# An expert layer on one core: ranks of tokens spread over the partitions by a constant row, and a wait moved to the product that reads what it waits for

## The chip, the cores and the metric

The kernel runs on one core of a Trainium2 chip. What counts is the device time of one execution in microseconds. The kernel before took 1609.48 us, the median of three runs (1607.04 to 1609.98). The trace below is of one further execution, taken with the profiler.

## What is computed

One layer of a hybrid decoder over 512 tokens of width 1024: a mixer (gated delta rule heads and a gated linear recurrence), cross-attention to 256 memory rows, and a mixture of experts, with a norm ahead of each and a last one at the end. The change lies in the mixture of experts and in the few microseconds ahead of it:

```python
logits = xt @ w_router + b_router            # 512 tokens, 32 experts
top_logit, top_e = lax.top_k(logits, 4)      # four experts for each token
gate = softmax(top_logit)
# rows of one expert stand together, padded to blocks of 128
def expert_block(xblk, e):
    gt = minimum(xblk @ w_gate[e] + b_gate[e], 7)
    up = clip(xblk @ w_up[e] + b_up[e], -7, 7)
    hid = (up + 1) * (gt * sigmoid(1.702 * gt))
    return hid @ w_down[e] + b_down[e]
# out[token] += gate * row, for each row of each block
```

All data are float32. Each of the three matrices of an expert is 1024 x 1024, so an expert has 12 MB of weights.

## The kernel before

**The expert loop.** Each expert's tokens are cut into blocks. A block with more than 64 tokens is *big*: its rows lie on 128 partitions and it is computed with weights split into a high and a low part (ACT writes the high part in `hi`, DVE the low one in `lo`, L2215; PE multiplies in L1759, L1745 and L1799). A block with up to 64 tokens is *small*: its rows lie on 64 partitions, and the two halves of a row (512 columns each) lie on partitions 0 to 63 and 64 to 127; PE multiplies by the weights as they are (`columns`, L1813). The loop runs over pairs: in one turn `expert` does one big block and `half_block` one small block, each with an expert of its own. After the loop one big and one small block are left. The weights come through `ring`, three slots of one matrix, each loaded in two halves of 2048 KB. SP issues a half when its place is free: for a big block when `lo` has read it, for a small one when PE has (`s_used`).

**Row transfers.** POOL issues, for each block, an indirect gather of the tokens' rows from `hn_rows` (`xg` for big blocks, L658; `xg_s` for small ones, L676), a gather of their gates (L670), the bias rows (L711, L742) and an indirect scatter-add of the results into `acc_rows` (L703 for big, L780 for small). The index of each partition comes from two tables: `row_tab` and `tok_tab` in `tabs` for big blocks, one column for each expert and block; `row_tab_s` and `tok_tab_s` in `tab_s` for small ones, where a token's number is doubled and `half_i` (0 or 1) is added. A partition with no token holds the number `NOBODY`, which is out of bounds, and the transfer skips it.

**How a token gets its partition.** DVE counts a token's rank among those of its expert. One-hot rows say for each token which partition it takes: `oh_pos` compares the rank with `ef[:, 288:416]`, the numbers 0 to 127 in order (L616; POOL in L649 for 12 of 16, DVE in L2317 for the others), `oh_first` does it for the first block, whose rows PE picks by a product and not by a gather (L2297). PE multiplies `oh_pos` by `oh_blk` and gets the tables. So rank r of a block lies on partition r.

**The entry of the loop.** DVE ends the counting, writes the low part of weight chunk 3 (`lo(3, 4)`, L2352), then the low part of the first block's rows (`x_lo`), then `row_tab` and `tok_tab`. It waits until the residual rows have been sent (`acc_in`) and writes `row_tab_s` and `tok_tab_s` (L2368, L2369). POOL meanwhile clears buffers and builds `sel_s`, the picker that PE multiplies by `bias_s` to spread the small block's bias rows (L725 to L727). Then it waits for the small tables (L729), copies their lower 64 partitions onto the upper ones by a transfer (L730), sends the gates (L732), waits until the copy has landed and begins with `half_rows_in`. PE waits for `sel_s` once, ahead of the loop (L1857); it reads it in `expert` behind the transposes of `xg_s` (L1775) and of the first half of the hidden rows.

Of the kernel before, what the change touches and what calls it, by code (L numbers as in the profile page):

```python
# [20 lines left out]
ALU = mybir.AluOpType  # L21
# [5 lines left out]
I32 = mybir.dt.int32  # L27
U32 = mybir.dt.uint32

P = 128  # L30
# [4 lines left out]
def build_layer(nc, x, mem, norm_mix, w_in, dn_conv, dn_a_log, dn_dt_bias, dn_norm, rg_conv, rg_conv_b,  # L35
# [4 lines left out]
    NT = T // P  # L40
# [14 lines left out]
    HP = P // 2  # L55
# [17 lines left out]
    with ExitStack() as ctx:  # L73
# [19 lines left out]
        tab_s = sb("tab_s", [P, 512], I32)  # L93
# [31 lines left out]
        extra = sb("extra", [P, 8, T])  # L125
# [154 lines left out]
        sel_s_ready, SEL_S, tab_s_ready, TAB_S = sel_ready, 2, gexp_ready, 2  # L280
# [115 lines left out]
        sum_mm, SUM_MM = out_mm, 8  # L396
        sum_ready, SUM = h1_ready, 8
# [109 lines left out]
        def _(pool):  # L507
            chain = [0]

            def link(ins):  # L510
                chain[0] += 1
                ins.then_inc(pool_c, 1)
                pool.wait_ge(pool_c, chain[0])
# [106 lines left out]
            link(pool.iota(it_i[:, 419:420], pattern=[[0, 1]], base=1 - SLOTS, channel_multiplier=1))  # L620
            link(pool.tensor_copy(ef[:, 64:80], it_i[:, 64:80]))
# [26 lines left out]
            for j in range(N_POOL):  # L648
                pool.tensor_scalar(oh_pos[:, j], ef[:, 288:416], pos_f[:, j:j + 1], None, ALU.is_equal).then_inc(ohp_ready, 1)  # L649
# [79 lines left out]
            pool.wait_ge(tab_s_ready, TAB_S)  # L729
            pool.dma_start(tab_s[HP:P, 0:TAB_COLS], tab_s[0:HP, 0:TAB_COLS]).then_inc(tab_s_in, 16)  # L730
# [3 lines left out]
            pool.wait_ge(tab_s_in, 16)  # L734
# [558 lines left out]
        def _(pe):  # L1293
# [446 lines left out]
            def expert(b):  # L1740
# [38 lines left out]
                for h in range(2):  # L1779
                    pe.wait_ge(hid_ready, at(b, 2, h + 1))  # L1780
                    for k in range(4):
                        last = pe.transpose(quarters(2 + h)[:, k], hk[:, h, k], ident[:])
                    last.then_inc(hidt_done, 1)
                    if h == 0:
                        pe.wait_ge(bias_s_in, b[0] * 16 + 16)
                        for j in range(2):
                            last = pe.matmul(ps[:, j], sel_s[:, j], bias_s[:], start=True, stop=False)
                        last.then_inc(s_front, 1)
# [68 lines left out]
            pe.wait_ge(sel_s_ready, SEL_S)  # L1857
# [18 lines left out]
        def _(dve):  # L1876
            chain = [0]

            def link(ins):
                chain[0] += 1  # L1880
                ins.then_inc(dve_c, 1)
                dve.wait_ge(dve_c, chain[0])
# [329 lines left out]
            def lo(c, count):  # L2212

                dve.wait_ge(hi_ready, count)
                dve.tensor_tensor(split_w(c, 1), ring[:, (GM + c // KT) % 3, c % KT], split_w(c, 0), ALU.subtract).then_inc(lo_ready, 1)  # L2215
# [80 lines left out]
            for t in range(NT):  # L2296
                last = dve.tensor_scalar(oh_first[:, t], ef[:, 288:416], 1.0, extra[:, 5, 224 + t:225 + t], ALU.add, ALU.is_equal)  # L2297
# [17 lines left out]
            for j in range(NT * TOPK):  # L2315
                if j >= N_POOL:
                    dve.tensor_scalar(oh_pos[:, j], ef[:, 288:416], extra[:, 5, 176 + j:177 + j], None, ALU.is_equal)  # L2317
                dve.tensor_scalar(oh_blk[:, j], ef[:, 288:288 + E * CAP], blk_f[:, j:j + 1], ef[:, 64 + j:65 + j], ALU.is_equal, ALU.mult).then_inc(ohb_ready, 1)
# [33 lines left out]
            lo(3, 4)  # L2352
# [5 lines left out]
            dve.tensor_tensor(x_lo[:, 512:D], xt[:, 512:D], x_hi[:, 512:D], ALU.subtract).then_inc(xlo_ready, 1)  # L2358

# [7 lines left out]
            dve.wait_ge(acc_in, 16 * NT)  # L2367
            dve.tensor_copy(row_tab_s, row_tab)  # L2368
            dve.tensor_scalar(tok_tab_s, row_tab, 2, 1, ALU.arith_shift_right, ALU.arith_shift_left).then_inc(tab_s_ready, 1)  # L2369
# [144 lines left out]
```

## Time and profile before

| | us |
|---|---|
| median of three runs | 1609.48 |
| the profiled execution | 1609.93 |
| its span, first to last instruction | 1608.3 |

| engine | busy us | share of the span |
|---|---|---|
| PE (products) | 1495.6 | 93% |
| DVE | 949.9 | 59% |
| ACT | 796.7 | 50% |
| POOL | 468.7 | 29% |

The page gives the mean granted clock of PE as 0.976 and the mean rate of all transfers as 291 GB/s. Over its last two thirds the DMA engines are busy nine tenths or more in every slice. Read the tables with care: products are pipelined and their ends are modelled, so PE's 93% is not a share of its peak, and shares are means over stages with different limits. Below, the share of the DMA engines is the mean over the 16 engines of a core; as packets overlap a little, a stretch can print more than 1.

### The profile page before, as it was taken

The page shows a single profiled execution, that of the slowest core. Times are in us where ns is not written, and L with a number is a line of the kernel's source. Part 1 is how long each engine was busy: PE and PEld are TensorE (multiplying, and loading weights), DVE is VectorE, ACT ScalarE, POOL GpSimd, SP SyncE. Part 2 cuts the span into 40 slices and gives each one's busy share as a digit, 9 for nine tenths or more (in the row PEclk, how much of TensorE's full clock was granted, in tenths as well). Part 3 has the DMA queues.
Part 4 walks back from the last instruction along what each step waited for, and adds up shares of the span by engine and source line. Part 5 has one row for each costly group of instructions (what it writes and reads, how often), then busy time and mean ns, then how long its engine had stood idle before and what let it go on. Part 6 is the DMA issues. An engine that isn't in the chain of part 4 may idle for free.

```text
span 1608.3 us, 20688 instructions
## 1 busy us (share of the span) xinstructions
PE 1495.6 (93%) x7087; PEld 1034.9 (64%) x7087; DVE 949.9 (59%) x1112; ACT 796.7 (50%) x1004; POOL 468.7 (29%) x561
## 2 busy tenths in 40 slices
PE   8999899999999799999898999989989889898896
PEld 6778689687868667566475564654746647456472
DVE  5558886855347858457365473663835637457373
ACT  4554575555345447447265373552744626447252
POOL 4454462100003533133141331322313324133121
PEclk9999999999999899999999999999999999999998
DMA  7302200034032799999999999999999999999993
GB/s 274 132 18 100 105 1 8 20 125 189 0 116 109 288 344 419 414 417 420 416 404 412 392 408 405 391 419 393 408 401 384 424 377 412 391 385 418 391 380 149
DMA packets 54108, 468.73 MB, mean 291 GB/s; under 512 B 11519, under 2 KB 12672, under 8 KB 29490
## 3 DMA queue, kind: packets, MB, share of 16 engines
q1 hardware_dynamic: 43856, 451.22, 68.5%
q0 software_dynamic: 10016, 16.88, 4.4%
q8 instruction: 27, 0.44, 0.1%
q14 instruction: 15, 0.12, 0.0%
q10 hardware_dynamic: 194, 0.06, 0.0%
HBM read 456.52 MB, written 19.67 MB: 296 GB/s over the span
## 4 chain that ended last, share of the span: by engine, by line
PE 58%; DMA 22%; DVE 9%; ACT 6%; issue 4%; POOL 1%; SPq 0%; ACTq 0%; POOLq 0%; DVEq 0%
DMA ring<-in_w_up_dram 15%; PE ps L1813 12%; PE ps L1347 11%; PE ps L1799 11%; PE ps L1759 8%; DMA ring<-in_w_gate_dram 5%; PE ps L1520 5%; ACT wsp L1167 2%; PE ps L1745 2%; DMA extra<-in_b_down_dram 1%; DVE wf L1904 1%; DVE extra L2422 1%; PE ps L1454 1%; DVE extra L2424 1%; PE ps L1442 1%
## 5 line engine op out<-in xcount | busy, mean ns | idle before, releaser
L2215 DVE TENSOR_TENSOR wsp<-ring,wsp 128x1024 fp32r<-128x1024 f32 x256 | 300.5, 1219 | 119.8 <-ACT wsp L1244 98.0
L655 POOL TENSOR_TENSOR guard<-guard 1x1 f32<-1x1 f32 x173 | 83.1, 480 | 692.5 <-ACT y_s L1260 208.8
L1813 PE MATMUL ps<-ring,xs_t 128*64 128x512 f32 x1024 | 223.3, 594 | 0.0
L1759 PE MATMUL ps<-wsp,x_hi 128*128 128x512 f32 x576 | 173.0, 426 | 50.3 <-DVE wsp L2215 44.8
L1167 ACT ACTIVATE wsp<-ring 128x1024 fp32r<-128x1024 f32 x196 | 196.4, 1052 | 41.0 <-PE ps L1745 17.9
L1759 PEld LDWEIGHTS ps<-wsp,x_hi 128*128 128x128 f32 x576 | 118.4, 208 | 90.0 <-DVE wsp L2215 58.2
L1347 PE MATMUL ps<-act_hi,wf 128*128 128x512 f32 x512 | 165.3, 404 | 3.8 <-issue 2.1
L1813 PEld LDWEIGHTS ps<-ring,xs_t 128*64 128x64 f32 x1024 | 72.1, 137 | 142.7 <-issue 142.4
L2215 DVE TENSOR_TENSOR wsp_b<-ring,wsp_b 128x1024 fp32r<-128x1024 f32 x128 | 152.4, 1220 | 10.8 <-ACT wsp_b L1244 9.9
L1904 DVE TENSOR_TENSOR wf<-ring,wf 128x1024 fp32r<-128x1024 f32 x64 | 84.4, 1322 | 96.9 <-ACT wf L842 96.8
L842 ACT ACTIVATE wf<-ring 128x1024 fp32r<-128x1024 f32 x80 | 84.3, 1055 | 115.6 <-PE ps L1347 62.6
L1813 PE MATMUL ps<-ring,hs_t 128*64 128x512 f32 x512 | 115.6, 600 | 3.3 <-DMA ring<-in_w_down_dram 1.3
L1347 PEld LDWEIGHTS ps<-act_hi,wf 128*128 128x128 f32 x512 | 95.6, 188 | 31.5 <-issue 9.8
L2450 DVE TENSOR_TENSOR gs_s<-ps,gs_s 128x512 f32<-128x512 f32 x16 | 11.1, 691 | 176.3 <-ACT gs_s L1249 176.2
L1167 ACT ACTIVATE wsp_b<-ring 128x1024 fp32r<-128x1024 f32 x98 | 100.6, 1054 | 18.9 <-PE ps L1799 15.1
L1244 ACT ACTIVATE wsp<-ring 128x1024 fp32r<-128x1024 f32 x60 | 58.5, 1046 | 100.4 <-DMA ring<-in_w_gate_dram 100.4
L1347 PE MATMUL ps<-act_lo,wf 128*128 128x512 f32 x256 | 100.9, 394 | 0.0
L1759 PE MATMUL ps<-wsp,x_lo 128*128 128x512 f32 x288 | 96.9, 420 | 0.0
L1520 PE MATMUL ps<-wf,act_hi 128*128 128x512 f32 x256 | 83.0, 405 | 4.2 <-DVE wf L1904 3.3
L1813 PEld LDWEIGHTS ps<-ring,hs_t 128*64 128x64 f32 x512 | 35.9, 138 | 76.1 <-issue 66.8
L1237 ACT ACTIVATE extra<-ps,gate_sb 128x512 f32<-128x512 f32 x32 | 20.3, 684 | 110.0 <-PE ps L1799 110.0
L1254 ACT ACTIVATE hs_t<-ps 128x256 f32<-128x256 f32 x16 | 6.2, 385 | 132.7 <-PE ps L1834 132.7
(434 smaller groups left out, 2797.2 us busy)
## 6 DMA issues: line engine op xcount, KB each, us to landing
ring<-in_w_gate_dram SPq DMA_DIRECT2D x64, 2048.0 KB, 23.2
ring<-in_w_up_dram SPq DMA_DIRECT2D x64, 2048.0 KB, 25.5
ring<-in_w_down_dram SPq DMA_DIRECT2D x64, 2048.0 KB, 24.8
ring<-in_w_in_dram SPq DMA_DIRECT2D x6, 2048.0 KB, 11.8
ring<-in_w_ckv_dram SPq DMA_DIRECT2D x4, 2048.0 KB, 10.9
ring<-in_w_out_dram SPq DMA_DIRECT2D x2, 2048.0 KB, 9.9
ring<-in_w_cq_dram SPq DMA_DIRECT2D x2, 2048.0 KB, 10.1
ring<-in_w_co_dram SPq DMA_DIRECT2D x2, 2048.0 KB, 9.9
```

Source lines behind the costliest of these rows:

```text
L655: return pool.tensor_tensor(guard[:, i:i + 1], guard[:, 0:1], guard[:, 0:1], ALU.mult)
L842: act.activation(parts_of(f, 0), piece(f), ACT.Copy).then_inc(wfh_ready, 1)
L1167: act.activation(split_w(c, 0), ring[:, m, k], ACT.Copy).then_inc(hi_ready, 1)
L1244: act.activation(split_w(c, 0), ring[:, GM, c], ACT.Copy).then_inc(hi_ready, 1)
L1347: last = pe.matmul(o, parts_of(f, w)[:, k], a[:, k], start=(k == 0 and w == 0 and a is a_hi), stop=(k == KT - 1 and a is a_lo))
L1520: last = pe.matmul(ps[:, banks[b]], a[:, rows + kk, ts], parts_of(f, w)[:, kk], start=(first and kk == 0 and a is a_hi and w == 0), stop=( ...
L1745: o = pe.matmul(ps[:, bank + i], xp[:, c % KT * P:(c % KT + 1) * P], split_w(c, w)[:, i * 512:(i + 1) * 512], start=False, stop=(last_k an ...
L1759: last = pe.matmul(ps[:, 2 * j + i], xp[:, k * P:(k + 1) * P], split_w(c, part)[:, i * 512:(i + 1) * 512], start=False, stop=(k == KT - 1 ...
L1799: last = pe.matmul(ps[:, 4 + i], xp[:, k * P:(k + 1) * P], split_w(c, part)[:, i * 512:(i + 1) * 512], start=(k == 0 and xp is hid_hi and ...
L1813: last = pe.matmul(ps[i * HP:(i + 1) * HP, bank], x[:, c % HALF, c // HALF * HP:(c // HALF + 1) * HP], ring[:, (GM + j) % 3, c, i * 512:(i ...
L1904: dve.tensor_tensor(parts_of(f, 1), piece(f), parts_of(f, 0), ALU.subtract).then_inc(wfl_ready, 1)
L2215: dve.tensor_tensor(split_w(c, 1), ring[:, (GM + c // KT) % 3, c % KT], split_w(c, 0), ALU.subtract).then_inc(lo_ready, 1)
```

## The change

A new row `place` of 128 constants takes the place of the numbers 0 to 127. POOL builds it with four iotas and a copy ahead of the counting. Partition p, written in bits as h b l l c u m, takes the rank 8h + 2l + c + 32u + 64m + 16 (b xor c), where l has two bits. So ranks 0 to 63 lie on the even partitions. The small table is therefore no copy of partitions 0 to 63: two transfers take every second partition of `tabs` into the lower and the upper half of `tab_s`, and POOL doubles the token numbers by adding the table to itself; DVE's wait and its two writes are dropped. `lo(3, 4)` moves behind `x_lo`. PE's wait for `sel_s` moves from ahead of the loop to the product that reads it.

```diff
-        sel_s_ready, SEL_S, tab_s_ready, TAB_S = sel_ready, 2, gexp_ready, 2
+        sel_s_ready, SEL_S = sel_ready, 2
...
+        place, place_i = extra[:, 3, 256:256 + P], extra[:, 3, 384:384 + P].bitcast(I32)
...
+            by_bits = place_i.rearrange("p (h b l c u m) -> p h b l c u m", h=2, b=2, l=4, c=2, u=2)
+            for c in range(2):
+                for m in range(2):
+                    link(pool.iota(by_bits[:, :, :, :, c, :, m], pattern=[[8, 2], [-16 if c else 16, 2], [2, 4], [32, 2]],
+                                   base=17 * c + 64 * m, channel_multiplier=0))
+            link(pool.tensor_copy(place, place_i))
...
-                pool.tensor_scalar(oh_pos[:, j], ef[:, 288:416], pos_f[:, j:j + 1], None, ALU.is_equal).then_inc(ohp_ready, 1)
+                pool.tensor_scalar(oh_pos[:, j], place, pos_f[:, j:j + 1], None, ALU.is_equal).then_inc(ohp_ready, 1)
...
-            pool.wait_ge(tab_s_ready, TAB_S)
-            pool.dma_start(tab_s[HP:P, 0:TAB_COLS], tab_s[0:HP, 0:TAB_COLS]).then_inc(tab_s_in, 16)
+            for h in range(2):
+                pool.dma_start(tab_s[h * HP:(h + 1) * HP, 0:TAB_COLS], tabs[0:P:2, 0:TAB_COLS]).then_inc(tab_s_in, 16)
...
-            pool.wait_ge(tab_s_in, 16)
+            pool.wait_ge(tab_s_in, 32)
+            link(pool.tensor_tensor(tok_tab_s, tok_tab_s, tok_tab_s, ALU.add))
...
                     if h == 0:
+                        pe.wait_ge(sel_s_ready, SEL_S)
                         pe.wait_ge(bias_s_in, b[0] * 16 + 16)
...
-            pe.wait_ge(sel_s_ready, SEL_S)
             with pe.Fori(0, n_pairs) as n:
...
-                last = dve.tensor_scalar(oh_first[:, t], ef[:, 288:416], 1.0, extra[:, 5, 224 + t:225 + t], ALU.add, ALU.is_equal)
+                last = dve.tensor_scalar(oh_first[:, t], place, 1.0, extra[:, 5, 224 + t:225 + t], ALU.add, ALU.is_equal)
...
-                    dve.tensor_scalar(oh_pos[:, j], ef[:, 288:416], extra[:, 5, 176 + j:177 + j], None, ALU.is_equal)
+                    dve.tensor_scalar(oh_pos[:, j], place, extra[:, 5, 176 + j:177 + j], None, ALU.is_equal)
...
-            lo(3, 4)
 
             xt = ps[:, 6:8, :].rearrange("p b f -> p (b f)")
             dve.wait_ge(x0_hi, 1)
             dve.tensor_tensor(x_lo[:, 0:512], xt[:, 0:512], x_hi[:, 0:512], ALU.subtract)
             dve.wait_ge(xhi_ready, 1)
             dve.tensor_tensor(x_lo[:, 512:D], xt[:, 512:D], x_hi[:, 512:D], ALU.subtract).then_inc(xlo_ready, 1)
+            lo(3, 4)
...
-            dve.wait_ge(acc_in, 16 * NT)
-            dve.tensor_copy(row_tab_s, row_tab)
-            dve.tensor_scalar(tok_tab_s, row_tab, 2, 1, ALU.arith_shift_right, ALU.arith_shift_left).then_inc(tab_s_ready, 1)
```

## Rows read from the trace of the kernel before

**Rows 1.** The page's chain that ended last, its costliest lines.
```profile
DMA ring<-in_w_up_dram 15%; PE ps L1813 12%; PE ps L1347 11%; PE ps L1799 11%; PE ps L1759 8%; DMA ring<-in_w_gate_dram 5%; PE ps L1520 5%; ACT wsp L1167 2%; PE ps L1745 2%; DMA extra<-in_b_down_dram 1%; DVE wf L1904 1%; DVE extra L2422 1%; PE ps L1454 1%; DVE extra L2424 1%; PE ps L1442 1%
```

**Rows 2.** The chain in order of time: start us, us, what.
```profile
648.70 13.91 PE ps L1813 x64
...
708.63 13.91 PE ps L1813 x64
...
773.21 13.91 PE ps L1813 x64
787.13 26.18 DMA ring<-in_w_up_dram
...
838.45 13.91 PE ps L1813 x64
```

**Rows 3.** Stretches: length, busy us (count) of five engines, PEclk, DMA share, GB/s.
```profile
722.50:1512.00 789.50, 735.76 (x3251) 463.14 (x3249) 437.76 (x434) 391.10 (x432) 229.61 (x303) 0.97 0.99 402
605.60:722.50 116.90, 115.95 (x527) 73.23 (x527) 71.08 (x69) 64.78 (x71) 35.13 (x45) 1.00 1.01 417
545.00:575.00 30.00, 24.63 (x98) 20.17 (x99) 22.66 (x32) 16.58 (x17) 14.77 (x27) 0.83 0.99 369
575.00:605.60 30.60, 29.80 (x142) 16.71 (x141) 11.89 (x14) 8.02 (x13) 8.41 (x12) 1.00 0.88 333
```

**Rows 4.** Stretches within one turn of the expert loop.
```profile
787.00:826.00 39.00, 34.94 (x156) 24.66 (x154) 27.27 (x27) 26.50 (x28) 12.64 (x18) 0.96 1.01 421
826.00:832.00 6.00, 5.89 (x27) 4.41 (x26) 6.00 (x7) 4.19 (x6) 4.87 (x5) 1.00 0.95 395
...
841.00:852.40 11.40, 11.40 (x55) 3.73 (x52) 0.71 (x2) 0.60 (x1) 0.98 (x1) 1.00 0.96 355
```

**Rows 5.** SP's timeline; DMA issues from 787 to 1480: count, KB each, us to landing.
```profile
829.29 5.61 SPq L470 DMA_DIRECT2D ring<-in_w_down_dram  x2
...
ring<-in_w_down_dram SPq DMA_DIRECT2D x42, 2048.0 KB, 25.5
```

**Rows 6.** A stretch near the end, and ACT's timeline where the last biases arrive.
```profile
1565.00:1575.80 10.80, 10.80 (x53) 3.42 (x50) 0.00 (x0) 0.00 (x1) 0.41 (x1) 1.00 0.65 207
...
1575.80 1.06 ACT L1278 ACTIVATE wsp<-extra 96x1024 fp32r<-96x1024 f32 x1 [12.78 <-DMA extra<-in_b_down_dram]
```

**Rows 7.** DMA issues of the whole span, POOL's: count, median us to landing.
```profile
xg_s<-hn_rows,tab_s POOLq DMA_INDIRECT x16, 9.4
...
acc_rows<-extra,idx POOLq DMA_INDIRECT x16, 12.9
```

**Rows 8.** Timeline at the loop's entry (PE, line L1775, DVE, POOL): start us, us, instruction.
```profile
544.12 0.73 PE L1734 MATMUL ps<-bias,sel 128*128 128x512 f32 x2 [0.59 <-issue]
550.37 2.07 PE L1759 MATMUL ps<-wsp,x_hi 128*128 128x512 f32 x4 [5.52 <-POOL sel_s L727]
...
L1775 PE MATMUL ps<-ident,xg_s x4: 272/272/273, 575.1 to 575.5; 128*128 128x128 f32 x4
...
543.12 1.22 DVE L2215 TENSOR_TENSOR wsp<-ring,wsp 128x1024 fp32r<-128x1024 f32 x1
...
544.86 0.68 DVE L2358 TENSOR_TENSOR x_lo<-ps,x_hi 128x512 fp32r<-128x512 f32 x1
...
549.99 0.64 POOL L730 DMA_DIRECT2D tab_s<-tab_s  x1
...
559.03 1.51 POOL L676 DMA_INDIRECT xg_s<-hn_rows,tab_s  x1 [0.64 <-issue]
```

**Rows 9.** POOL's timeline ahead of the router: start us, us, instruction, idle before.
```profile
479.96 1.35 POOL L608 TENSOR_TENSOR w_rt<-w_rt,par 128x256 f32<-128x256 f32 x1 [174.04 <-PE ps L1520]
...
482.54 0.23 POOL L616 IOTA extra<- 128x128 int32 x1
...
487.05 0.29 POOL L630 TENSOR_SCALAR_AFFINE_SELECT extra<-ones 128x128 f32<-128x128 f32 x1
...
492.72 5.78 POOL L639 TENSOR_TENSOR chan<-resid,xn 128x1024 f32<-128x1024 f32 x2 [5.22 <-DVE resid L2110]
```

## The prediction

> **What bounds the kernel now.** I read the page's chain first. Its largest single entry is not an engine but a transfer, the up matrix on its way into `ring` [rows 1]. The chain in order of time then shows the expert loop settling into two paces. The 64 products of a small block (L1813) begin at 648.70 and 708.63, a turn of 59.9 us; later they begin at 773.21 and 838.45, a turn of 65.2 us, and between them stands a 26 us wait for the up matrix [rows 2]. A turn moves the same twelve matrix halves of 2048 KB [rows 5] early and late, so 59.9 us is what the engines need and 65.2 us is what the transfers need. From about 722 us on the loop is bound by the DMA engines.
>
> The stretches say the same with rates: 417 GB/s in the quick turns, 402 GB/s from 722.5 to 1512, with the mean share of the 16 DMA engines at 1.01 and 0.99 [rows 3]. Since packets overlap a little, 1.01 is what "all 16 busy" prints as. Inside one late turn the missing part has a place: the share is 1.01 until 826, but 0.95 from 826 to 832 and 0.96 from 841 to 852.4, where the rate falls to 355 GB/s [rows 4]. That is the reading on which everything hangs. The two halves of the down matrix issued from 829.29 need some 25.5 us to land, so at 841 they are still in flight [rows 5]. Some engines have run out of work while others still have a queue: the 16 engines carry unequal loads, and a matrix half has landed only when the slowest has brought its part.
>
> Weights come as full 128-partition tiles. Unequal are the row transfers that POOL issues, a gather and a scatter-add for nearly every block: sixteen scatter-adds for the big blocks, sixteen gathers for the small ones [rows 7]. 512 tokens times 4 choices over 32 blocks is 64 rows a block on average, and rows past the count are skipped. A block of 72 uses partitions 0 to 71 and nothing above. If an engine serves a group of neighbouring partitions, nine of sixteen groups have 8 rows and seven have none. The tail agrees: from 1565 to 1575.8, while the last biases are still awaited (they land at 1575.8), the mean share is only 0.65 [rows 6]. The queues drain one after another.
>
> **The change, part by part.**
>
> *Ranks spread by `place`.* It puts the first 64 ranks on the even partitions and scatters neighbouring ranks over the groups. A block of 72 then gives 4 or 5 rows to each group. No transfer is added; the load is dealt out differently. The gain is the excess of the slowest engine over the mean, which shows twice: as idle time of the others during the loop, and as their lead when the queues drain. Idle per turn from the stretches: 0.06 x 6 + 0.05 x 11.4 = 0.93 us [rows 4]; from the mean share, (1.01 - 0.99) x 65.2 = 1.3 us [rows 3]. From 722.5 to 1512 there are 789.5 / 65.2 = 12.1 turns: 11.3 to 15.8 us. The drain: (1.01 - 0.65) x 10.8 = 3.9 us [rows 6]. Together 15.2 to 19.7 us. Not all of it goes: a block of 72 still has 5 against a mean of 4.5 where it had 8, and a small block of 56 rows keeps 8 against 7. I estimate from these counts that a quarter remains, which leaves 11.4 to 14.8 us. The other end comes from the rates: were the bytes of that stretch moved at 417 GB/s, it would take 789.5 x 402 / 417 = 761.1 us, 28.4 less [rows 3]. That is too kind, because in the quick turns part of the slow engines' work was only put off. I take 17, nearer to the direct count than to the rate, since the share rows do not see the lead that the quick engines carry all through the loop. PE allows it: its own pace is 59.9 against 65.2, room for 5.3 x 12.1 = 64 us [rows 2, 3].
>
> Here a rule of the Trainium skill speaks against the change. The trace first: 417 GB/s were held for 116.9 us by this one core [rows 3]. The Trainium skill, page "DMA: Bandwidth & Descriptors", section "Specifications", gives the HBM limit of one core as about 358 GB/s; if that were the bound, evening out engines would gain nothing in the loop and the sum would shrink to the loop's entry. The measured rate is above it, so the measurement decides. The same page, section "The descriptor swizzle", lists which partitions an engine writes in a full transfer: groups of four neighbours, engines 0 to 7 in the lower 64 partitions and 8 to 15 in the upper. By it the new row would put a rank's low four bits on the engine; no row here names an engine, and the sum does not need it.
>
> *The wait for `sel_s` moved into the block.* PE finishes the first bias product at 544.12 + 0.73 = 544.85 and then stands until 550.37, 5.52 us, and what ends it is POOL's picker [rows 8]. The picker is first read at the small block's biases, right behind the `xg_s` transposes at 575.1 [rows 8]. Late next is `x_lo`, which DVE ends at 544.86 + 0.68 = 545.54; since `lo(3, 4)` (1.22 us from 543.12) now goes behind it, it ends near 544.4 [rows 8]. So PE starts 5.5 us sooner. Only the DMA engines can pass that on: their share is 0.99 from 545 to 575, but 0.88 from 575 to 605.6, (1.01 - 0.88) x 30.6 = 4.0 us in which the loop's first refills had to wait for PE and DVE [rows 3]. I take 4.0, with 0 and 5.5 as ends. `lo(3, 4)` itself is needed by the fourth chunk only. Inside the loop the wait is met from the first turn on; behind it on PE stand the bias products and the down products, and a wait that is already met is no row here: nothing to at most some tenths of a us a turn, on an engine with 5 us to spare.
>
> *The small table.* DVE loses a wait and two writes of a 128x129 table, some tenths of a us ahead of the first codes that SP waits for; a gain too small to enter. POOL issues two transfers instead of one (0.64 us more [rows 8]) and adds the token table to itself: between 0.29 us (the nearest POOL row by size, 128x128) and 1.35 us (128x256) [rows 9]. Queued behind that on POOL are the first gathers: `xg_s` goes from 559.03 to some 560 to 561 and lands 9.4 us later, near 570 [rows 7, 8], while PE, 5.5 us ahead, wants it at 569.6. At most a us, once, and while DMA has work. SP issues nothing more and waits for nothing new.
>
> *Building `place`.* Four iotas and a copy on POOL, 4 x 0.23 + 0.29 and the gaps, about 1.5 us, beside an idle 5.22 us of POOL before L639 waiting for DVE [rows 9]. Nothing; 1.5 us at most were that cover gone.
>
> Sum: 17 + 4 = 21 us. The profiled execution took 1609.9 us (span 1608.3), 0.5 above the median of 1609.5. So 1589 us, with ends 1609.9 - 33.9 = 1576 and 1609.9 - 11.4 = 1598.
>
> **Rivals.**
> A, *a shared ceiling*: the 16 engines draw on one rate, and idle ones leave it to the others. For it: the rate is near the same all along, 402 to 417. Against: it falls to 355 exactly where the share falls [rows 4]. Then only the entry is won: 1606 us (1604 to 1610).
> B, *the change does not spread anything*: the rows of a transfer are dealt out to the engines after the skipped ones are dropped, wherever they lie. Then loads are even already and the loop stays: 1606 us too. Against: something makes loads unequal, and no other transfer is short of rows.
> C, *slower*: an engine serves every sixteenth partition. Then 72 neighbouring ranks are even now (4 or 5 each), and the new row, with the first 64 ranks on even partitions, gives 8 engines 8 rows each and the others almost none. The excess that I mean to remove would be added in full, 17 / 0.75 = 23 us, less 4 for the entry: 1629 us. It decides from the point where engines go by a partition's low bits. Against it: the uneven drain before the change [rows 6].
>
> **How the numbers follow.** Forecast 0.76 (1576 to 1600), A 0.09, B 0.07, C 0.08. About 0.2% (3.2 us) can be told from no change by a measurement of this kernel, so 1606 is on the edge: of A and B I count 0.10 as faster and 0.06 as the same. Faster 0.86, same 0.06, slower 0.08. The range 1580 to 1606 leaves out C, the upper part of A and B, and the last few us of the forecast's low end, under 0.2 together.
>
> **What would show it.** Right: late turns of about 64 us instead of 65.2; no stretch of a turn with a share under 0.99; a higher rate than 402 GB/s from 722 to 1500; a share above 0.65 in the ten us before the last biases land; PE's first L1759 near 545 and a share above 0.88 in the 30 us after 575. Wrong: turns still at 65.2 with dips at the same places (A or B), or deeper dips and longer turns (C). The prediction fails too if the first `xg_s` comes several us late, or if the turn falls to 60, where PE takes over.

## The result, and the profile after

The changed kernel takes 1578.54 us (median of four runs, 1577.77 to 1581.18); the kernel before, run beside it, 1608.49 us. The ratio is 0.9817, with a 95% interval of 0.9801 to 0.9832. The forecast was 1589 us, so the direction was right; the time lies 1.5 us below the low end of the range, 1580. The profiled execution has a span of 1577.4 us, 30.9 less than before.

The chain that ended last, as the page gives it for the changed kernel (its costliest lines; L1809, L1823 and L1768 are L1799, L1813 and L1759 of before):

```profile
PE ps L1356 11%; PE ps L1809 10%; PE ps L1823 10%; PE ps L1768 10%; DMA ring<-in_w_gate_dram 10%; PE ps L1529 5%; DMA ring<-in_w_up_dram 4%; DMA ring<-in_w_down_dram 3%; ACT wsp L1176 2%; DMA extra<-in_b_down_dram 1%; DVE wf L1913 1%; PE ps L1463 1%; DVE wsp L2224 1%; DVE extra L2428 1%; PE ps L1451 1%
```

Against [rows 1] the loop is still bound by transfers (17% of the span in the three matrices, 20% before), but the up matrix has fallen from 15% to 4% and is no longer the chain's largest entry.

The pace is read best from SP's timeline, where a small block's gate matrix is issued once in each turn (start us, us, instruction). Of the kernel before, the first, the third, the fourth and the last of fifteen such issues:

```profile
592.55 3.76 SPq L470 DMA_DIRECT2D ring<-in_w_gate_dram  x2
...
712.40 3.76 SPq L470 DMA_DIRECT2D ring<-in_w_gate_dram  x2
776.97 3.76 SPq L470 DMA_DIRECT2D ring<-in_w_gate_dram  x2
...
1500.20 3.76 SPq L470 DMA_DIRECT2D ring<-in_w_gate_dram  x2
```

The same four issues of the kernel after:

```profile
595.80 3.76 SPq L472 DMA_DIRECT2D ring<-in_w_gate_dram  x2
...
715.63 3.76 SPq L472 DMA_DIRECT2D ring<-in_w_gate_dram  x2
775.52 3.76 SPq L472 DMA_DIRECT2D ring<-in_w_gate_dram  x2
...
1475.91 3.76 SPq L472 DMA_DIRECT2D ring<-in_w_gate_dram  x2
```

From these eight rows the 30.9 us can be laid out. The loop is entered 3.25 us later (595.80 against 592.55). Two quick turns of 59.9 us are the same in both. The third turn is still quick after (59.9) and was late before (64.6): 4.7 us. The eleven late turns that follow take (1500.20 - 776.97) / 11 = 65.75 us before and (1475.91 - 775.52) / 11 = 63.67 us after: 2.08 us a turn, 22.8 us. From the last issue to the end it was 108.1 us and is 101.5: 6.6 us. So -3.3 + 4.7 + 22.8 + 6.6 = 30.8. (These are two single executions; between the medians it is 30.0 us.)

The stretches of [rows 3], [rows 4] and [rows 6] in the kernel after (length, busy us and count of five engines, PEclk, DMA share, GB/s; the last one is the ten us ahead of the last biases, which now land at 1547.6):

```profile
722.50:1512.00 789.50, 751.62 (x3364) 463.35 (x3361) 453.18 (x449) 405.36 (x449) 222.87 (x307) 1.00 1.01 417
605.60:722.50 116.90, 115.28 (x528) 73.96 (x528) 72.94 (x72) 65.35 (x72) 33.77 (x45) 1.00 1.01 418
545.00:575.00 30.00, 22.02 (x93) 17.75 (x91) 22.68 (x27) 18.51 (x18) 19.32 (x28) 0.90 0.97 385
575.00:605.60 30.60, 28.39 (x126) 16.70 (x126) 7.65 (x8) 5.67 (x8) 7.76 (x13) 0.90 0.74 274
826.00:832.00 6.00, 6.00 (x28) 4.93 (x27) 5.68 (x6) 2.12 (x2) 2.58 (x3) 1.00 1.02 419
841.00:852.40 11.40, 10.83 (x56) 4.24 (x52) 2.48 (x4) 1.00 (x3) 2.13 (x5) 1.00 1.02 406
1536.70:1547.50 10.80, 10.80 (x54) 3.66 (x52) 0.00 (x0) 0.00 (x0) 1.59 (x1) 1.00 0.80 300
```

The eleven late turns as one stretch, before and then after:

```profile
776.97:1500.20 723.23, 673.58 (x2972) 423.67 (x2970) 400.01 (x396) 358.55 (x396) 209.93 (x275) 0.97 0.99 401
775.52:1475.91 700.39, 665.80 (x2972) 409.47 (x2970) 399.69 (x396) 358.09 (x396) 199.69 (x275) 1.00 1.01 417
```

The work is the same: 2972 products in both, and 723.23 x 401 = 290 MB against 700.39 x 417 = 292 MB. PE's granted clock went from 0.97 to 1.00, too, and its products took 7.8 us less, 0.7 us a turn. How much of that is a part of the 2.08 us a turn, and how much only went into PE's waits, no run separates.

In the loop all is as the forecast's mechanism wants it: 417 GB/s where there were 402, as many as in the quick turns; share 1.02 at both places of the turn that had 0.95 and 0.96; 0.80 instead of 0.65 while the queues drain. The row transfers land sooner too. These are the rows that answer to [rows 5] and [rows 7] (count, KB each or none, median us from issue to landing; the first is of the stretch 787 to 1480):

```profile
ring<-in_w_down_dram SPq DMA_DIRECT2D x44, 2048.0 KB, 23.3
...
xg_s<-hn_rows,tab_s POOLq DMA_INDIRECT x16, 9.1
acc_rows<-extra,idx POOLq DMA_INDIRECT x16, 11.7
```

At the entry it went the other way: from 575 to 605.6 the share fell from 0.88 to 0.74, where it was to rise. The timelines there, of PE, DVE and POOL after (start us, us, instruction, idle before it and what ended that; L734, L735 and L738 are L726, L727 and L730 of before):

```profile
542.97 1.29 PE L1768 MATMUL ps<-wsp,x_hi 128*128 128x512 f32 x4
577.21 1.11 PE L1784 MATMUL ps<-ident,xg_s 128*128 128x128 f32 x4 [10.19 <-DMA xg_s<-hn_rows,tab_s]
...
547.65 1.21 DVE L2224 TENSOR_TENSOR wsp_b<-ring,wsp_b 128x1024 fp32r<-128x1024 f32 x1
548.79 4.61 DVE L2224 TENSOR_TENSOR wsp<-ring,wsp 128x1024 fp32r<-128x1024 f32 x4
553.33 2.55 DVE L2224 TENSOR_TENSOR wsp_b<-ring,wsp_b 128x1024 fp32r<-128x1024 f32 x2
...
547.76 7.06 POOL L734 TENSOR_SCALAR_AFFINE_SELECT y_s<-y_s 128x256 f32<-128x256 f32 x1
554.89 1.26 POOL L735 CAST sel_s<-y_s 128x256 fp32r<-128x256 f32 x1
556.10 1.21 POOL L738 DMA_DIRECT2D tab_s<-tabs  x2
...
564.76 0.65 POOL L743 TENSOR_TENSOR tab_s<-tab_s 128x129 int32<-128x129 int32 x1 [6.65 <-DMA tab_s<-tabs]
...
569.83 1.12 POOL L684 DMA_INDIRECT xg_s<-hn_rows,tab_s  x1 [0.17 <-issue]
```

And the picker in the kernel before, with the landing of the one small-table copy and of the two that replace it (issues of the stretch 540 to 575, before and then after):

```profile
549.16 0.42 POOL L726 TENSOR_SCALAR_AFFINE_SELECT y_s<-y_s 128x256 f32<-128x256 f32 x1
549.64 0.40 POOL L727 CAST sel_s<-y_s 128x256 fp32r<-128x256 f32 x1
...
tab_s<-tab_s POOLq DMA_DIRECT2D x1, 64.5 KB, 4.6
```
```profile
tab_s<-tabs POOLq DMA_DIRECT2D x2, 64.5 KB, 7.2
```

PE starts its products early, at 542.97, as forecast. But with PE freed, DVE writes low parts without a gap from 547.65 on, some 8 us, and POOL's second select, 0.42 us before, takes 7.06 us beside them. The small table's transfers are issued at 556.10 (before 549.99), and the first `xg_s` at 569.83, 10.8 us later than before [rows 8]. PE stands 10.19 us for it.

### The profile page after: what moved, and what is told of

It reads as the page before. It is cut to its first block, busy times and chain, and to the rows that moved or that the text cites. A ratio compares the mean times of both kernels' runs of the same rounds, so it can differ in the third digit from the quotient of the medians.

```text
span 1577.4 us, 20709 instructions
## 1 busy us (share of the span) xinstructions
PE 1481.0 (94%) x7087; PEld 1017.5 (65%) x7087; DVE 945.2 (60%) x1110; ACT 796.2 (50%) x1004; POOL 464.0 (29%) x568
## 4 chain that ended last, share of the span: by engine, by line
PE 58%; DMA 20%; DVE 9%; ACT 7%; issue 4%; POOL 2%; POOLq 0%; SPq 0%; ACTq 0%; DVEq 0%
PE ps L1356 11%; PE ps L1809 10%; PE ps L1823 10%; PE ps L1768 10%; DMA ring<-in_w_gate_dram 10%; PE ps L1529 5%; DMA ring<-in_w_up_dram 4%; DMA ring<-in_w_down_dram 3%; ACT wsp L1176 2%; DMA extra<-in_b_down_dram 1%; DVE wf L1913 1%; PE ps L1463 1%; DVE wsp L2224 1%; DVE extra L2428 1%; PE ps L1451 1%
## 5 line engine op out<-in xcount | busy, mean ns | idle before, releaser
L663 POOL TENSOR_TENSOR guard<-guard 1x1 f32<-1x1 f32 x173 | 73.5, 425 | 663.2 <-ACT y_s L1269 199.7
L1823 PE MATMUL ps<-ring,xs_t 128*64 128x512 f32 x1024 | 223.3, 594 | 0.0
L1768 PE MATMUL ps<-wsp,x_hi 128*128 128x512 f32 x576 | 159.5, 399 | 21.9 <-DVE wsp L2224 21.9
L1823 PEld LDWEIGHTS ps<-ring,xs_t 128*64 128x64 f32 x1024 | 72.1, 137 | 142.7 <-issue 142.4
L2224 DVE TENSOR_TENSOR wsp_b<-ring,wsp_b 128x1024 fp32r<-128x1024 f32 x128 | 152.4, 1219 | 10.8 <-ACT wsp_b L1253 10.5
L1768 PEld LDWEIGHTS ps<-wsp,x_hi 128*128 128x128 f32 x576 | 107.4, 190 | 59.9 <-DVE wsp L2224 37.3
L1823 PE MATMUL ps<-ring,hs_t 128*64 128x512 f32 x512 | 113.4, 595 | 1.8
L1768 PE MATMUL ps<-wsp,x_lo 128*128 128x512 f32 x288 | 90.2, 395 | 0.0
L1823 PEld LDWEIGHTS ps<-ring,hs_t 128*64 128x64 f32 x512 | 36.5, 137 | 71.6 <-issue 71.0
```

The lines of the kernel that those rows point to most:

```text
L663: return pool.tensor_tensor(guard[:, i:i + 1], guard[:, 0:1], guard[:, 0:1], ALU.mult)
L1768: last = pe.matmul(ps[:, 2 * j + i], xp[:, k * P:(k + 1) * P], split_w(c, part)[:, i * 512:(i + 1) * 512], start=False, stop=(k == KT - 1 ...
L1823: last = pe.matmul(ps[i * HP:(i + 1) * HP, bank], x[:, c % HALF, c // HALF * HP:(c // HALF + 1) * HP], ring[:, (GM + j) % 3, c, i * 512:(i ...
```

## The experiments

Two theories, one for each end of the result. **Theory 1**: the late turn waits for the fullest of the 16 DMA engines, and how full it is follows from how many rows a transfer has on neighbouring partitions; the spread ranks take 2.1 us off each late turn and all of the total's gain. Its rivals are a gain that comes from the entry, and engines that are uneven for another cause. **Theory 2**: the entry loses because DVE's unbroken writes hold POOL's picker, and the small table with it; the rival is that only the added transfer and add make `xg_s` late. "Late turn" is always the mean of eleven, read as above from one execution; kernels with the same partitions agree in it within 0.06 us. Ratios are to the kernel before, run beside it. Its median was 1605.2 to 1608.5 us beside the different runs, so times of different runs are compared by their ratios.

| run | us | ratio, 95% interval | late turn us |
|---|---|---|---|
| kernel after | 1578.5 | 0.9817 (0.9801 to 0.9832) | 63.67 |
| x1 spread ranks alone | 1577.4 | 0.9827 (0.9811 to 0.9844) | 63.70 |
| x2 entry alone, ranks in order | 1610.9 | 1.0036 (1.0024 to 1.0049) | 65.69 |
| x3 after, POOL's picker early | 1569.9 | 0.9783 (0.9767 to 0.9800) | 63.69 |
| x4 plain even/odd spread | 1591.8 | 0.9913 (0.9896 to 0.9929) | 64.41 |
| x5 ranks mirrored | 1597.0 | 0.9939 (0.9923 to 0.9956) | 64.71 |
| x6 after, DVE waits for POOL | 1576.8 | 0.9818 (0.9801 to 0.9834) | 63.70 |
| x7 as x3, ranks in order | 1601.6 | 0.9971 (0.9960 to 0.9981) | 65.75 |
| x8 as x2, bias rows high | 1605.5 | 0.9995 (0.9985 to 1.0004) | 65.32 |
| x9 as x3, bias rows spread | 1567.5 | 0.9761 (0.9745 to 0.9778) | 63.21 |
| x10 as x5, bias rows high | 1608.7 | 1.0016 (1.0007 to 1.0026) | 65.54 |

**x1 and x2, one part each.** x1 puts the entry back as it was and keeps the ranks:

```diff
-                        pe.wait_ge(sel_s_ready, SEL_S)
...
+            pe.wait_ge(sel_s_ready, SEL_S)
             with pe.Fori(0, n_pairs) as n:
...
+            lo(3, 4)
             xt = ps[:, 6:8, :].rearrange("p b f -> p (b f)")
...
-            lo(3, 4)
```

x2 keeps the entry and puts the ranks in order, with the small table from the lower half:

```diff
-                    link(pool.iota(by_bits[:, :, :, :, c, :, m], ...
+            link(pool.iota(place_i, pattern=[[1, P]], base=0, channel_multiplier=0))
...
-                pool.dma_start(tab_s[h * HP:(h + 1) * HP, 0:TAB_COLS], tabs[0:P:2, 0:TAB_COLS]).then_inc(tab_s_in, 16)
+                pool.dma_start(tab_s[h * HP:(h + 1) * HP, 0:TAB_COLS], tabs[0:HP, 0:TAB_COLS]).then_inc(tab_s_in, 16)
```

> The changed kernel with its loop entry put back as it was: PE waits for the picker ahead of the loop, and the low part of weight chunk 3 is written ahead of x_lo. The ranks stay spread. Theory 1 (the DMA engine with most rows sets the late turns, and spreading the ranks gives the whole gain): late turns of 63.7 us as in the changed kernel, against 65.7 before; the first small block begins at about 588 as before, not at 592; total 1573 to 1577, a little below the changed kernel's 1578.5. Rival (part of the gain comes from the entry): 1582 or more.

> The changed kernel with the ranks in order again (rank r on partition r; the small table is taken from partitions 0 to 63). The moved wait and the moved write stay. Theory 1: late turns of 65.7 us as before. Theory 2 (PE starts early, so DVE writes without a pause, and POOL, which builds the picker beside it, is held up): POOL's second selection for the picker takes some 7 us instead of 0.4, the first gather for a small block starts near 570 instead of 559, and the total is 1609 to 1614, no faster than before. The prediction on record had the entry at 4 us of gain: 1604 to 1606.

The ranks alone give the whole gain (0.9827, the kernel after 0.9817), with the late turn of after; at 1577.4 us x1 stays 0.4 above the range that was expected. The entry alone is a loss of 0.36% and leaves the turn at 65.69. The two don't simply multiply: 0.9827 x 1.0036 = 0.9862, more above 0.9817 than the intervals explain. With the ranks spread the entry's loss isn't seen in the run times, though the kernel after issues its first gate matrix 3.2 us later than x1 (595.80 against 592.56) and ends 2.4 us later in the traces (1577.4 against 1575.0). Why is not shown.

x1 also has the added transfer and the add without the long stretch: its second select takes 1.38 us, and its first `xg_s` goes at 563.63, 4.6 us later than before. PE, which starts late there, doesn't wait for it. In x2 it was POOL's cast, not the select, that lay beside DVE's writes, and it was stretched in the select's place (POOL's timeline):

```profile
549.67 0.41 POOL L730 TENSOR_SCALAR_AFFINE_SELECT y_s<-y_s 128x256 f32<-128x256 f32 x1
550.16 9.31 POOL L731 CAST sel_s<-y_s 128x256 fp32r<-128x256 f32 x1
```

**x3 and x7, the picker ahead of DVE's writes.** In x3 POOL's clearing of buffers and its picker move ahead of its wait for the big tables, with their own waits:

```diff
+            pool.wait_ge(acc_in, 16 * NT)
+            link(pool.memset(xg_s[:], 0.0))
...
+            pool.tensor_copy(sel_s[:].rearrange("p j f -> p (j f)"), y_s[:, 0:2 * P]).then_inc(sel_s_ready, 1)
             pool.wait_ge(tab_step, 3)
```

x7 is x3 with the ranks in order, by the edit of x2.

> The changed kernel with POOL's clearing of buffers and its building of the picker moved ahead of its wait for the tables, into the 7 us in which it is idle and DVE has no long writes. Theory 2: the selection takes 0.4 us, the first gather for a small block starts 10 us or more sooner (near 556), PE does not wait for it at 577, and the total falls by 5 to 9 us against the changed kernel: 1569 to 1574. Rival (the entry is bound by the weights anyway, POOL's delay is hidden): no change, 1577 to 1580.

> x3_pool_early with the ranks in order again: the loop's entry alone, without POOL's delay. The prediction on record had the entry at 4.0 us of gain, with 0 and 5.5 as ends. If that term was right but for POOL's delay: about 8 us below x2_entry_only's ratio of 1.0036 to the kernel before, a ratio of 0.996 to 0.999 (1599 to 1604 against 1605). Rival (with crowded rows the loop is bound so that an earlier entry gives nothing): a ratio of 1.000 or above.

x3 is 8.7 us below the kernel after by the medians and 5.5 us by the ratios; in the traces its first gate issue comes 9.4 us sooner (586.36 against 595.80). POOL's timeline, and the stretch after 575:

```profile
541.76 0.48 POOL L682 TENSOR_SCALAR_AFFINE_SELECT y_s<-y_s 128x256 f32<-128x256 f32 x1
542.30 0.40 POOL L683 CAST sel_s<-y_s 128x256 fp32r<-128x256 f32 x1
547.32 1.22 POOL L738 DMA_DIRECT2D tab_s<-tabs  x2 [4.62 <-DVE tabs L2375]
...
560.15 1.11 POOL L699 DMA_INDIRECT xg_s<-hn_rows,tab_s  x1 [0.64 <-issue]
...
575.00:605.60 30.60, 29.91 (x142) 14.38 (x142) 11.47 (x13) 8.42 (x11) 4.88 (x8) 1.00 1.01 401
```

The select and the cast are back at 0.4 us, the first `xg_s` goes 9.7 us earlier than in the kernel after, PE doesn't wait for it, and the share is 1.01 where it was 0.74. x7 shows what the entry is worth by itself when POOL isn't held: 0.9971, 4.7 us of 1606.3 (3.1 to 6.4 by the interval), with the late turns untouched (65.75). It isn't the entry as it was forecast, since POOL's picker lies ahead of its wait there and not behind it. Here entry and ranks do combine: 0.9971 x 0.9827 = 0.9799, and x3 measured 0.9783.

**x6, only DVE's overlap removed.** DVE waits for the picker ahead of its loop, so that the writes start behind it:

```diff
+            dve.wait_ge(sel_s_ready, SEL_S)
             with dve.Fori(0, n_pairs) as n:
```

> The changed kernel with one wait more: DVE waits for the picker before it goes on with the loop's low parts. Nothing else moves; POOL builds the picker where it did. Theory 2 (DVE's writes without a pause hold POOL up): POOL's selections and the cast take 0.4 to 0.5 us each, the picker is there near 549, the first gather for a small block starts near 559, and the total falls below the changed kernel's 1578.5, to 1570 to 1575, although DVE waits. Rival (POOL is slowed by something else, the transfers or PE): the selection still takes 5 us or more and the total rises by as much, to 1583 or more.

```profile
549.30 1.38 POOL L734 TENSOR_SCALAR_AFFINE_SELECT y_s<-y_s 128x256 f32<-128x256 f32 x1
550.75 0.40 POOL L735 CAST sel_s<-y_s 128x256 fp32r<-128x256 f32 x1
551.09 1.21 POOL L738 DMA_DIRECT2D tab_s<-tabs  x2
...
574.25 1.12 PE L1784 MATMUL ps<-ident,xg_s 128*128 128x128 f32 x4 [5.74 <-DMA xg_s<-hn_rows,tab_s]
```

The stretched instructions are short again (7.06 to 1.38, 1.26 to 0.40), so it is DVE's writes that hold POOL. The total hardly moved, 0.9818 against 0.9817: the expectation of a gain was a miss. In the trace the first gate issue comes 2.7 us sooner than in the kernel after (593.13 against 595.80), about as much as the interval of a ratio is wide to either side. PE still stands 5.74 us, since the picker starts only once the tables are done, and the two transfers land late. The entry has two costs, and this run removes one of them.

**x4, a weaker spread.** Even and odd partitions only, without mixing the neighbours:

```diff
+            link(pool.iota(place_i.rearrange("p (i m) -> p i m", m=2), pattern=[[1, P // 2], [P // 2, 2]], base=0, channel_multiplier=0))
```

> The changed kernel with a plainer row of ranks: rank r on partition 2r below 64, rank 64 + r on partition 2r + 1. A block of 72 has 64 rows spread evenly and 8 more crowded at the low partitions; a small block lies in order, as before the change. Theory 1: most of the gain comes from the first 64 rows of the big blocks, so late turns of 63.7 to 64.3 us and a total of 1578 to 1586. Rival (it needs the exact pattern, or the small blocks carry most of the excess): late turns above 65 us, 1595 or more.

It lands between the two expectations: a late turn of 64.41 us is (65.69 - 64.41) / (65.69 - 63.67) = 63% of the way from ranks in order to the full row. For a count take a block of 72 as an example. On sixteen groups of eight neighbouring partitions, as the prediction assumed, the fullest group has 8 rows with the ranks in order, 8 again in x4 (ranks 0 to 7 and 64 to 71 fill partitions 0 to 15) and 5 with the full row. By that count x4 would have gained nothing, so these groups don't hold. By the formula of the Trainium skill, page "DMA: Bandwidth & Descriptors", section "The descriptor swizzle", an engine writes two groups of four, 32 partitions apart, and the low bits of a rank choose the engine under the new row. Counted so, the fullest engine has 8, 6 or 5 rows against a mean of 4.5, an excess of 3.5, 1.5 or 0.5, which puts x4 at 67% of the way. From 66 to 80 rows the three counts are the same. The order of the three runs agrees with that. The page gives the formula for a full transfer, and no row here names an engine.

**x5, ranks mirrored.** Rank r on partition 127 - r, with the small table from the upper half. The counts per group are those of ranks in order, only turned round:

```diff
-            link(pool.iota(place_i, pattern=[[1, P]], base=0, channel_multiplier=0))
+            link(pool.iota(place_i, pattern=[[-1, P]], base=P - 1, channel_multiplier=0))
```

> The kernel of x2_entry_only with the order of ranks turned round: rank r on partition 127 - r, the small table taken from partitions 64 to 127. Rows crowd as before, at the other end. Theory 1 (what counts is how many rows the fullest DMA engine gets): late turns of 65.3 to 66 us and a total within 6 us of x2_entry_only's 1610.9. Rival (the low partitions are slow in themselves, or their engines carry other work, and place helps by leaving them): late turns near 64 us or below, a total of 1595 or less.

It lands halfway: 64.71 us, neither 65.7 nor 63.7. So the count of token rows alone, Theory 1 as first put, falls: the low partitions must carry something that the high ones don't, or be slower in themselves. What lies on the low partitions besides is the bias rows: `bias_s[0:8]` for every small block, `bias4[0:4]` for every big one, each row on one partition.

**x8 and x10, the bias rows moved.** In both the bias rows go to the partitions 120 to 127 and 124 to 127, and the pickers' bounds with them; x8 has the ranks in order, x10 has them mirrored:

```diff
-                pool.dma_start(bias_s[0:8], bias_half_r...
+                pool.dma_start(bias_s[120:128], bias_half_r...
-                pool.dma_start(bias4[0:4], bias_r...
+                pool.dma_start(bias4[124:128], bias_r...
```

> The change without its spread ranks (ranks in order, as in the run of the entry part alone: 1610.9 us, late turns of 65.69 us), and the bias rows of the small blocks moved from partitions 0..7 to 120..127, those of the big blocks from 0..3 to 124..127, the pickers' bounds with them. The token rows stay on the low partitions. Theory 1b (the low partitions' DMA engines carry the most token rows and the bias rows as well, and the turn waits for the fullest engine): this is the mirrored run the other way about, so late turns near 64.7 us and a total near 1597 us. Rival (the low partitions are slow for another reason than the bias rows): late turns stay at 65.7 us and the total at 1611 us.

> The mirrored run (token rows on the high partitions) with the bias rows on the high partitions too (120..127 and 124..127). It closes the square: late turns were 65.69 us with both low, 65.32 with the bias rows alone moved high, 64.71 with the token rows alone moved high. Theory 1 with the bias rows as the only other load: both together on either end cost the same, so 65.7 us and 1611 us. Theory 1c (something fixed loads the low partitions' engines as well): the bias rows cost here what they cost at the low end, 0.4 us, on top of the mirrored run: 65.1 us and about 1602 us. Rival (the bias rows belong to the low partitions' trouble alone, and away from there they cost nothing): 64.3 us or as the mirrored run, 1592 to 1597 us.

| late turn us | bias rows low | bias rows high |
|---|---|---|
| token rows low | 65.69 (x2) | 65.32 (x8) |
| token rows high | 64.71 (x5) | 65.54 (x10) |

Token and bias rows at the same end give 65.69 and 65.54 us, at opposite ends 65.32 and 64.71. To have the two kinds of rows together costs 0.37 us (low end) or 0.83 us (high end) of a turn, as it would if they load the same engines. x10 is nearest to Theory 1 with the bias rows as the only other load, which expected 65.7. But the square isn't even: x8 was to be x5 the other way about, at 64.7 us, with 65.7 for the rival, and met neither; its late turn is 0.61 us longer than that of x5. The executions behind the turns explain little of it: that of x5 was 2.2 us above its median and that of x10 2.6 us below, some 0.2 us a turn. Some 0.6 us of a turn is thus neither the count of token rows nor the bias rows. What it is stays open; no run here separates it.

**x9, everything spread.** x3 with the eight bias rows of a small block on every twelfth partition and the four of a big block on every eighth from 100, and the pickers' bounds with them:

```diff
-                pool.dma_start(bias4[0:4], bias_r...
+                pool.dma_start(bias4[100:128:8], bias_r...
-                pool.dma_start(bias_s[0:8], bias_half_r...
+                pool.dma_start(bias_s[0:96:12], bias_half_r...
```

> The change with POOL's work put ahead of its wait (1569.9 us, late turns of 63.69 us), and the bias rows spread as well: the eight of a small block on every twelfth partition from 0, the four of a big block on every eighth from 100. Theory 1b: with the token rows spread, the bias rows still make one engine the fullest; spreading them takes something off the late turn, at most what moving them took from ranks in order (0.98 us a turn, eleven turns): 63.2 us a turn and a total of 1560 to 1568 us. Rival: the DMA engines are now full on the average (share 1.01) and the turn is bound by all sixteen: 63.7 us and 1570 us.

The late turn falls to 63.21 us, as Theory 1b had it, and 1567.5 us is the shortest time of all runs. Over eleven turns that is 5.3 us. The medians show 2.3 of it and the spans of the two traces 2.5 (1565.6 against 1568.1), and the ratio's interval overlaps that of x3. Of the missing 2.8 us in the traces, 0.5 stand at the first gate issue (586.87 against 586.36), 0.9 between the last one and the landing of the last biases, and 1.3 behind that landing. PE's timeline there in x9, and in x3:

```profile
1538.79 1.13 PE L1844 MATMUL ps<-ident,up_s 128*128 128x128 f32 x4 [3.73 <-DVE up_s L2461]
1539.57 3.10 PE L1865 MATMUL ps<-wsp,bias 96*128 96x512 f32 x7
```
```profile
1542.58 0.75 PE L1844 MATMUL ps<-ident,up_s 128*128 128x128 f32 x4 [2.39 <-DVE up_s L2461]
1543.09 1.85 PE L1865 MATMUL ps<-wsp,bias 96*128 96x512 f32 x7
```

PE's longer wait (3.73 us against 2.39) costs nothing by itself, since its transposes start 4.5 us behind the landing in both. But the granted clock behind it is 0.59 in x9 (1538.79 to 1543.00) and 1.00 in x3 (1542.58 to 1547.00), and the same seven products take 1.25 us more.

## Why the prediction was right and wrong

**What bounds the loop: right.** Two paces, transfers as the bound of the later one, unequal engines as the cause. That the partitions of the rows are the cause is shown by the kernel after against x2, and by x3 against x7: the same transfers and bytes, other partitions, 2.0 us a turn. That they act through unequal engines is argued from the share, which no longer falls within a turn, and from the count in x4; no row names an engine, and the square leaves 0.6 us a turn unexplained. The prediction's "a shared ceiling" (A) falls with the rate, 417 GB/s where it was 402, and "does not spread anything" (B) with the turns of x1. "Slower" (C) falls with the sign, and with x4, where the first 64 ranks lie on even partitions and the turn is 1.3 us shorter.

**The ranks' term: the mis-sized one.** It was put at 17 us between 11.4 and 28.4. It measured 27.5 us from the first gate issue to the last, and 27.8 us as a whole by the run times of x1 (1605.15 - 1577.40). The failed step is the sentence that calls the rate's end "too kind, because in the quick turns part of the slow engines' work was only put off", and with it the choice of 17. With even queues the loop ran 789.5 us at 417 GB/s, exactly the quick turns' rate, so that rate was a rate that lasts. From the third gate issue to the last it was 787.8 us before, the rates make 787.8 x 402 / 417 = 759.5 us of it, and 760.3 us were measured. Something is put off in the quick turns: at 417 GB/s a turn of 59.9 us moves 25.0 MB and a late turn of 63.67 us 26.6 MB. But that is so with even queues too, and doesn't make the rate too high.

The direct count from the share rows fell short: 0.93 and 1.3 us a turn, where 2.08 were measured. Before, 402 GB/s at a share of 0.99 is 406 for a share of 1; after, 417 at 1.01 is 413. The share went up by 2.0% and the rate by 3.7%, so idle time read from the share found about half of the loss; why the rate fell more than the share no run shows. The quarter that was taken off for what remains was for token rows. What x9 shows to remain, 0.48 us a turn, lay on the partitions of the bias rows, which the prediction priced nowhere.

The sum's own ends, 1576 to 1598 us, hold the result, and the stated range cut the low one to 1580. That the forecast missed by only 10.5 us is in part luck: in the traces the ranks gained some 10 us more than forecast, and the entry, put at 4.0 us of gain, came 3.3 us late instead.

**The entry's term: wrong in sign, right in size where its cover held.** 4.0 us were forecast (0 to 5.5); the first small block's products start 3.3 us later instead. In the run times the loss shows in x2, and not in the kernel after against x1. The gain as such is there: 4.7 us in x7, where POOL isn't held. The step that failed is the part on the small table, "at most a us, once". It cost 10.8 us of `xg_s`, in two parts. The issue of the table came 6.1 us late (556.10 against 549.99), because DVE's writes, now beside the picker, stretched a 0.42 us select to 7.06 us. The prediction asked what follows PE's early start on the DMA engines, and not on DVE and POOL. A page did speak against it: the Trainium skill, "SBUF — State Buffer", section "Who interferes with whom", says that a DVE instruction with two SBUF inputs contends with a POOL instruction that reads SBUF. `lo` has the inputs `ring` and `wsp`, the select reads `y_s`, and 7.06 us beside DVE's writes against 0.42 agree. From the issue to the gather it took 13.7 us and not 9.0, the other 4.7: two transfers land after 7.2 us (median) and not 4.6, and the add and its queue stand behind them. This second part is in x1, x6 and x3 too; in x3 it is covered, as PE reaches the transposes only at 568.9.

**Building `place`: right.** The four iotas and the copy lie in POOL's wait for the residual, which shrank from 5.22 us [rows 9] to 2.88 (POOL's timeline after):

```profile
482.19 1.17 POOL L626 IOTA extra<- 128x32 int32 x4
...
491.33 5.77 POOL L647 TENSOR_TENSOR chan<-resid,xn 128x1024 f32<-128x1024 f32 x2 [2.88 <-DVE resid L2119]
```

**The moved wait inside the loop: right.** Nothing of it is seen; x1, without it, has the same late turn.

**The end of the kernel: in part forecast.** 6.6 us came behind the last gate issue. Up to the landing of the last biases it was 75.6 us before (1500.20 to 1575.80) and 71.7 after (1475.91 to 1547.59): 3.9 us, as much as the prediction counted for the drain. How they divide between the drain and the last late turn was not followed. The other 2.7 us lie behind the landing, and the prediction had nothing there. PE's timeline before, with the stretch in which those products lie, and then after:

```profile
1580.27 1.13 PE L1834 MATMUL ps<-ident,up_s 128*128 128x128 f32 x4 [3.88 <-DVE up_s L2455]
1581.05 3.34 PE L1855 MATMUL ps<-wsp,bias 96*128 96x512 f32 x7
1584.32 8.04 PE L1813 MATMUL ps<-ring,hs_t 128*64 128x512 f32 x32
...
1581.00:1585.00 4.00, 4.00 (x11) 2.49 (x12) 0.42 (x1) 0.38 (x1) 2.67 (x5) 0.50 0.78 308
```
```profile
1552.06 0.75 PE L1844 MATMUL ps<-ident,up_s 128*128 128x128 f32 x4 [2.66 <-DVE up_s L2461]
1552.57 1.85 PE L1865 MATMUL ps<-wsp,bias 96*128 96x512 f32 x7
1554.35 7.09 PE L1823 MATMUL ps<-ring,hs_t 128*64 128x512 f32 x32
...
1552.00:1556.00 4.00, 3.94 (x19) 2.35 (x21) 0.43 (x2) 0.38 (x1) 3.46 (x7) 1.00 0.90 362
```

Before, PE stood 3.88 us and came back at a granted clock of 0.50, 1.2 GHz; after, it stood 2.66 us and kept 2.4 GHz. The longer wait costs nothing by itself, since the transposes start 4.47 us behind the landing in both. What costs is the clock: from start to start the transposes take 0.27 us less after, the seven products 1.49, and the products of the hidden rows (8.04 against 7.09) 0.95, together 2.7 us.

**The signs to look for** held in the loop (63.67 us where "about 64" was asked, no dip, 417 GB/s, 0.80 in the drain, PE's first product at 543) and failed at the one place that the prediction named as able to fail: the first `xg_s` came late, and the share behind 575 fell.

## What to carry to other kernels

When queues of transfers drain unevenly, look which partitions the short row transfers touch, small constant rows among them, and spread all of them; size the gain from the rate that the same loop holds where nothing is late, not from the share of busy time. When a wait is moved off an engine, follow what the engines that it used to hold back will now run, and which instruction on another engine lies beside that. A step priced at "a us, once" needs its whole path to the next reader, landing included.

## What the runs showed of the hardware

What I had not expected: POOL's 128x256 select or cast, 0.4 us alone, took 7.06 us (after) and 9.31 us (x2) beside back-to-back DVE writes of 1.2 us each that read two SBUF tiles. The select lay over some six of them, the cast over eight. One core held 417 GB/s for 789.5 us. The mean share of the DMA engines printed 0.99 and 1.01 for rates that differ by 3.7%. And PE's granted clock fell to 1.2 GHz behind idle times of 3.88 us (before; 0.50 in the stretch) and 3.73 us (x9; 0.59) near the end, and not behind 2.66 (after) and 2.39 (x3), and that clock was all of the 2.7 us that the end gained behind the last biases.
